# The rotary exchange of neighbouring partitions: a TensorE product replaced by a VectorE shuffle

### Which function is being tuned?

```python
def apply_rope(x, cos, sin):
    xf = x.astype(jnp.float32).reshape(x.shape[:-1] + (HEAD_DIM // 2, 2))
    x0, x1 = xf[..., 0], xf[..., 1]
    cc = cos[None, :, None, :]
    ss = sin[None, :, None, :]
    out = jnp.stack([x0 * cc - x1 * ss, x0 * ss + x1 * cc], axis=-1)
    return out.reshape(x.shape).astype(x.dtype)
...
    q = rms_norm(q.reshape(b, t, A_HEADS, HEAD_DIM), q_gain)
    k = rms_norm(k.reshape(b, t, A_KV_HEADS, HEAD_DIM), k_gain)
...
        q = apply_rope(q, rope[0], rope[1])
        k_rot = apply_rope(k, rope[0], rope[1])
```

### Which lines change?

The exchanged copy is made by a `stream_shuffle` of VectorE, from tF in SBUF into the same PSUM bank, with a mask that swaps lanes 2i and 2i+1 in each group of 32 partitions. The signs of `rmat` move into the sine table: the Sin activation that makes `ropeS` scales its argument with -1 on even partitions and +1 on odd ones. GpSimd, which overwrites tF in place, now waits for the shuffle where it had waited for the product. `rmat` and its setup go.

```diff
+SWAP = [i ^ 1 for i in range(32)]
...
-                if s["st"].S:
-                    for name, key in s["a2f"]:
-                        pe.wait_ge(sg[name], key)
-                    pe.wait_ge(sg["a_qk"], (s["n"], "id"))
-                    mm(aux_bank(s["a2"]), lhsT=rmat[:], rhs=b["tF"][s["x"] % 4][:], start=True, stop=True).then_inc(*sg["p_qk"].mark((s["n"], "rot")))
...
-                ac(out=(ropeS if s["dst"] == "S" else ropeC)[:], in_=tmp_h[:], func=AF.Sin).then_inc(*sg["a_rope"].mark(s["i"]))
+                ac(out=(ropeS if s["dst"] == "S" else ropeC)[:], in_=tmp_h[:], func=AF.Sin, scale=tmp_s[:, 6:7] if s["dst"] == "S" else 1.0).then_inc(*sg["a_rope"].mark(s["i"]))
...
-                tsc(out=rmat[:], in0=tmp_f[:], scalar1=1.0, scalar2=tmp_s[:, 5:6], op0=ALU.is_equal, op1=ALU.mult).then_inc(*d.mark())
-                tsc(out=tmp_f2[:], in0=tmp_f[:], scalar1=-1.0, scalar2=tmp_s[:, 1:2], op0=ALU.is_equal, op1=ALU.mult).then_inc(*d.mark("f2"))
-                dve.wait_ge(d, "f2")
-                tt(out=rmat[:], in0=rmat[:], in1=tmp_f2[:], op=ALU.subtract).then_inc(*d.mark())
+                tsc(out=tmp_s[:, 6:7], in0=tmp_s[:, 1:2], scalar1=2.0, scalar2=-1.0, op0=ALU.mult, op1=ALU.add).then_inc(*d.mark("s6"))
...
                     rot = aux_bank(s["a2"])
-                    dve.wait_ge(sg["p_qk"], (n, "rot"))
+                    for name, key in s["a2f"]:
+                        dve.wait_ge(sg[name], key)
+                    dve.wait_ge(sg["a_qk"], (n, "id"))
+                    v.stream_shuffle(out=rot, in_=qn, mask=SWAP).then_inc(*d.mark((n, "sw")))
+                    dve.wait_ge(d, (n, "sw"))
                     tt(out=rot, in0=rot, in1=ropeS[:, t0:t0 + 512], op=ALU.mult).then_inc(*d.mark((n, "d1")))
                     dve.wait_ge(sg["g_qk"], n)
...
-                pool.wait_ge(sg["p_qk"], (n, "rot"))
+                pool.wait_ge(sg["d_qk"], (n, "sw"))
```

More of the change, by code:

```diff
@@ L736, in program @@
     ident = ar.alloc("ident", [128, 128], F32)
-    rmat = ar.alloc("rmat", [128, 128], F32)
     bones = ar.alloc("bones", [128, 128], BF16)
@@ L762, in program @@
     tmp_f = ar.alloc("tmp_f", [128, 128], F32)
-    tmp_f2 = ar.alloc("tmp_f2", [128, 128], F32)
     tmp_pi = ar.alloc("tmp_pi", [128, 4], I32)
```

### Where does the old version spend its time?

One profiled execution on the slowest core, in us unless ns is written; L12 is line 12 of the kernel. 1 busy time (PEld: TensorE's weight loads), 2 busy tenths in 40 slices (PEclk: granted clock), 3 DMA queues, 4 the chain that ended last, 5 costly groups with the idle time before them and its releaser, 6 DMA issues.

```text
span 3208.0 us, 55710 instructions; the slowest of 8 cores (3190.9 to 3208.0 us)
## 1 busy us (share of the span) xinstructions
PE 2744.0 (86%) x17869; PEld 1645.9 (51%) x17869; DVE 1884.1 (59%) x3502; ACT 1760.3 (55%) x2675; POOL 887.6 (28%) x957
## 2 busy tenths in 40 slices
PE   3577999989999998868879999997856999756999
PEld 2333333346666663434435666665433777333778
DVE  5554222259739826658876965952445883355882
ACT  1455999836526606668844644631634650754660
POOL 2221000015415524343322532531011443011440
PEclk9788999999999999989999999999877999987999
DMA  8300631025575690022133566578132559031556
GB/s 169 51 6 13 93 53 27 8 33 73 63 83 68 70 85 10 1 40 41 27 53 40 76 65 79 73 76 194 27 53 27 67 60 81 27 53 19 69 56 103
DMA packets 383139, 185.63 MB, mean 58 GB/s; under 512 B 192184, under 2 KB 376456, under 8 KB 382856
## 3 DMA queue, kind: packets, MB, share of 16 engines
q0 software_dynamic: 365056, 151.01, 40.1%
q1 hardware_dynamic: 17800, 31.06, 3.0%
HBM read 317.31 MB, written 15.73 MB: 104 GB/s over the span
## 4 chain that ended last, share of the span: by engine, by line
PE 53%; DVE 16%; ACT 13%; issue 11%; DMA 3%; POOL 2%; SPq 1%; DVEq 1%; ACTq 0%; POOLq 0%
PE psall L915 40%; ACT PT L1224 9%; DVE zt L1573 6%; PE psall L1001 4%; PE psall L1074 3%; PE psall L1092 2%; DVE zt L1575 1%; PE psall L1013 1%; DMA xst<-xs 1%; DVE fF L1560 1%; PE psall L1110 1%; DVE rl L1514 1%; DVE rl L1523 1%; ACT h L1259 1%; DMA ys<-xst 1%
## 5 line engine op out<-in xcount | busy, mean ns | idle before, releaser
L915 PE MATMUL psall<-h,ring 128*128 128x258 bf16 (+2 forms) x7040 | 966.0, 295 | 19.1 <-ACT h L1259 13.2
L915 PEld LDWEIGHTS psall<-h,ring 128*128 128x128 bf16 x7040 | 663.1, 97 | 322.3 <-issue 86.4
L1267 ACT ACTIVATE zt<-psall,cwT 128x341 f32<-128x341 f32 (+2 forms) x880 | 531.4, 604 | 381.4 <-POOL actT L1684 256.5
L1224 ACT ACTIVATE PT<-psall,negB 128x1024 bf16<-128x1024 f32 (+2 forms) x464 | 587.9, 1346 | 96.5 <-PE psall L1074 87.7
L1575 DVE SCALAR_TENSOR_TENSOR zt<-psall,cwT,zt 128x341 f32<-128x341 f32 (+2 forms) x880 | 473.4, 538 | 92.9 <-DVE zt L1573 1.8
L1684 POOL TENSOR_TENSOR actT<-zt,zt 128x341 bf16<-128x341 f32 (+2 forms) x440 | 369.4, 840 | 512.0 <-ACT zt L1274 320.8
L1573 DVE SCALAR_TENSOR_TENSOR zt<-psall,cwT,zt 128x341 f32<-128x341 f32 (+2 forms) x880 | 466.1, 530 | 26.5 <-ACT zt L1267 25.7
L915 PE MATMUL psall<-actT,ring 128*128 128x341 bf16 (+2 forms) x3520 | 465.4, 294 | 1.5 <-POOL actT L1684 1.3
L915 PEld LDWEIGHTS psall<-actT,ring 128*128 128x128 bf16 x3520 | 342.5, 97 | 122.0 <-issue 3.2
L1092 PE MATMUL psall<-PT,VA 128*128 128x512 bf16 (+3 forms) x1440 | 334.0, 344 | 49.0 <-DVE QA L1528 46.0
L1579 DVE SCALAR_TENSOR_TENSOR xT<-psall,modT,xT 128x342 f32<-128x342 f32 (+1 forms) x160 | 85.9, 537 | 333.6 <-PE psall L915 333.5
(11 more groups left out here) (186 smaller groups left out, 2744.4 us busy)
## 6 DMA issues: line engine op xcount, KB each, us to landing
ring<-w_up POOLq DMA_DIRECT2D x132, 512.0 KB, 7.7
ring<-w_down POOLq DMA_DIRECT2D x48, 704.0 KB, 8.4
ring<-w_mod POOLq DMA_DIRECT2D x24, 1024.0 KB, 9.8
xst<-xs SPq DMA_DIRECT2D x16, 512.0 KB, 8.4
ys<-xst SPq DMA_DIRECT2D x16, 512.0 KB, 5.1
ring<-w_in_even POOLq DMA_DIRECT2D x4, 1024.0 KB, 18.2
ring<-w_in_odd POOLq DMA_DIRECT2D x32, 128.0 KB, 5.4
ring<-w_out_odd POOLq DMA_DIRECT2D x16, 256.0 KB, 6.3
```

The lines of the kernel that those rows point to most:

```text
L915: last = mm(out, lhsT=l, rhs=r, start=(i == 0), stop=(i == len(pairs) - 1))
L1224: ac(out=b["PT"][s["x"] % 4][:, lo:hi], in_=score_banks(st, s["p"], lo, hi), func=AF.Exp, bias=negB[:, st.L:st.L + 1], scale=0.125).then_i ...
L1267: ac(out=b["zt"][s["x"] % 7][:, 0:ln], in_=bank5(s["m"])[:, 1:1 + ln], func=AF.Identity, bias=cwT[:, st.L, 3, jc:jc + 1], scale=cwT[:, st. ...
```

### How fast was the old version?

| | before |
|---|---|
| time, median of 3 (lowest, highest) | 3209.0 us (3207.82, 3436.63) |
| profiled execution: its own time | 3209.56 us |
| profiled execution: span of the slowest core | 3208.0 us |
| busy: TensorE / VectorE / ScalarE / GpSimd | 2744.0 / 1884.1 / 1760.3 / 887.6 us |
| chain that ended last | PE 53%, DVE 16%, ACT 13%, issue 11% |

### Faster or slower?

The kernel now needs 1.6% more time.

The change made the kernel slower: its undisturbed executions took 3259.02 and 3260.5 us, those of the kernel before 3207.82 and 3209.0 us; the ratio is 1.016 with a 95% interval of 1.0116 to 1.0204, so that it is slower beyond the noise, while a loss of over 2% is not shown.

The account below looks back on a forecast made before the run. TensorE was taken to pace both latent projections, VectorE to become layer 1's pace setter after the change. Layer 1 at -8 to +15 us, layer 0 at -9 and setup within 1 summed to about -5: 3204 us, between 3172 and 3238.

Parts of the forecast that it names:

- The size of the shuffle: VectorE, each unit of the latent projections: the shuffle over 128x512 fp32 takes 0.7 us, estimated by the stream transpose's 0.77 us.
- the wait behind it: VectorE, each unit: 0.2 us of waiting after the shuffle, on top of its 0.7 us.
- The wait for GpSimd: Each unit: GpSimd starts when the shuffle ends, takes 1.27 us; the sine product fills 0.7 us, so VectorE waits 0.78 us.
- The sum for a block of layer 1: Layer 1 latent projection: VectorE 36 + 8 = 44 us per block against 43; 40 units return nothing, -8 to +15 us.
- The step on layer 0: Layer 0 latent projection: VectorE idles in value and gating products; perhaps half of 18 us comes back, -9 us.
- What TensorE gave up: Both latent projection stages: the rotation fills about 0.9 us of TensorE per unit; over 60 units up to 54 us go.
- The other side: Strongest way to a loss: a layer 1 unit takes 4.1 us, not 3.24; 36 us more, 3245 us.
- Its third part, the lower clock: Layer 1, within the 36 us loss case: TensorE's pauses lower its clock; no size of its own given.

### Why was the prediction right or wrong?

It was wrong: next to no change was forecast (3204 us, 3172 to 3238), and the kernel took 3259 us, 1.6% more. The main cause, as measured: in the stretches that hold the rotation VectorE works through one ordered list, and the change put the 0.69 us shuffle on it and made a wait of 0.8 us for GpSimd stand in all 60 units, where there had been one of 0.7 us in 42 of them. In the first half of a block of layer 1 a unit now takes 3.75 us, where TensorE had set 3.24 us; where a modulation step and a value cast stand in the list too it takes 4.74 us, where it had taken 3.25 us and VectorE had been full already. The two latent projection stages grew by 48.2 us, nearly all of the kernel's 50 us. That the list is the cause is shown with TensorE's product kept in place: with GpSimd's late start put in alone the two stages grew by 23.8 us, with a shuffle put in alone by 23.2 us, with both by 63.8 us.

- **The size of the shuffle was right.** The forecast was 0.7 us, by the stream transpose; it took 690 ns. With 0.2 us for the wait behind it the forecast had 0.9 us a unit, and it was 0.79 us to the start of what depends on it.
- **The wait for GpSimd was right as a mechanism.** The forecast was that 0.78 us stands in every unit, and it does. VectorE waited for GpSimd 47.8 us in 60 units, where it had waited 29.3 us in 42. With GpSimd given a tile of its own in layer 1, so that it no longer waited for the shuffle, that stage fell from 201.1 to 176.5 us: 24.6 us, where layer 1 had lost 30.1 us. That is not the added wait alone: the tile of its own also took away the wait that had stood in the first half of a block before the change.
- **The sum for a block of layer 1 failed; this is the step that the loss hangs on.** It added the shuffle and the wait to VectorE's busy time of a block (27.4 us), got 44 us and set that against 43 us of time. It so took all of VectorE's idle time in a block as free to be filled. It was not. In the first block 10.8 us lie at the change of blocks, where VectorE ends the modulation steps and casts and then waits for the next block's first unit to come through TensorE and ScalarE, and that gap stayed (11.2 us). In the nine steps between units of one block, 28.4 us before, there was far less room, and in the second half of a block next to none; they became 38.0 us. The block takes 49.24 us in place of 39.25. The stage lost 30.1 us, not between -8 and +15.
- **The step on layer 0 failed, in its sign.** The forecast was 9 us back, since VectorE idles in the value and gating products behind the units. But the product was taken out of the units, and these are now paced by VectorE: their mean step in the first block went from 2.76 to 3.85 us ((147.07 - 136.04) / 4 and (154.32 - 138.93) / 4). The stretch behind them was bound by TensorE, held no rotation, and stayed at 24.0 us. VectorE's free time there could not be reached from the units. The stage lost 18.1 us.
- **What TensorE gave up was sized right, and came back elsewhere than forecast.** Some 0.9 us per unit went, 54 us. The forecast had 9 us of that come back in layer 0 and nothing in layer 1. With all of VectorE's new load in place and the product kept, the stages took 201.2 us (layer 0) and 211.9 us (layer 1); with the product gone, 196.4 and 201.1 us. The saving was worth 4.8 and 10.8 us, 15.6 us together.
- **The other side was named, and near the truth in layer 1.** It spoke of 4.1 us per unit in layer 1, 36 us more and 3245 us. The mean step in the first block was 4.23 us (38.03 / 9), and the stage of layer 1 grew by 30.1 us. It left out layer 0, with its 18.1 us. Its third part, the lower clock, is seen in the records but not in the pace of a unit: with GpSimd freed in layer 1 the clock of that stage stayed low (0.84, and 0.82 in the changed kernel) while the stage fell by 24.6 us.

### What carries over to other kernels?

Before work is moved from a busy engine to an idler one, lay the receiving engine's list out for one turn of the loop in the very stretch where the work lands, with its waits and with everything that another part of the pipeline drops into it; an average over the block mixes in idle time that cannot be reached. When an in-place operation of a second engine is released by the moved instruction, it inherits the receiving engine's backlog; a tile of its own for its result took 24.6 us off one stage here. Time freed on the engine that no longer sets the pace is worth little: 15.6 us of 54 us here.

### What did the runs show of the hardware?

In these traces VectorE's start-to-start time goes with whether the next operation waits on the last. Behind the last operation of a unit the shuffle, which doesn't wait for it, started 0.61 us later (1231.62 to 1232.23), before the recorded 0.69 us had ended. The operations that wait on the one ahead started 0.79 us (shuffle to sine product) and 0.86 us (addition to norm) later. Between fp32 operations of 128x512 a link that waits thus costs 0.18 to 0.25 us more than one that does not, beyond what a count of instructions tells.

TensorE fell from 2.4 to 1.2 GHz between its own short stretches of work when VectorE kept it waiting. TensorE's timeline of the changed kernel:

```profile
1240.29 1.03 PE L915 MATMUL psall<-ring,hT 128*128 128x256 bf16 x8
1241.16 0.27 PE L915 MATMUL psall<-rv,pick 128*128 128x256 bf16 x1
1245.12 0.59 PE L1008 MATMUL psall<-tB,bones 128*128 128x512 bf16 x1 [3.69 <-DVE QA L1447]
...
1249.87 0.58 PE L1008 MATMUL psall<-tB,bones 128*128 128x512 bf16 x1 [2.25 <-DVE QA L1447]
1250.25 1.91 PE L915 MATMUL psall<-ring,hT 128*128 128x256 bf16 x8
```

Eight products of 256 columns took 1.03 us at 1240.29, the higher rate, and after a wait of 3.69 us for VectorE 1.91 us at 1250.25, the lower one; in the kernel before they took 1.04 us. The Trainium skill, "TensorE: Matmul & The Clock Gate", section "What's actually happening", says that a hardware block gates the clock by how busy TensorE is, and knows these two rates; the trace agrees, with a granted clock of 0.83 over the first block of layer 1, where TensorE was busy 31.2 of 49 us. What the lower clock cost this kernel was not measured by itself; while it was low VectorE had nothing free in the rows of a unit, so little of it can have reached the pace.
